# Split operands for the statistics of the grouped norm in a hybrid SSD and pooling layer

**Profile.** The page is one execution under the profiler, slowest core; times in us unless marked ns, Lnnn a source line. Parts: engine busy times, 40 slices in busy tenths (PEclk is TensorE's granted clock), DMA queues, the critical chain, the costliest instruction groups (busy, mean ns, idle before and its releaser), DMA issues.

```text
span 982.9 us, 15859 instructions
## 1 busy us (share of the span) xinstructions
PE 973.9 (99%) x6353; PEld 874.8 (89%) x6353; DVE 755.4 (77%) x921; ACT 481.0 (49%) x670; POOL 204.0 (21%) x172
## 2 busy tenths in 40 slices
PE   9999999999999999999999999999999999999997
PEld 8999889998999878878788888899988999889986
DVE  6888478985698788765579796798956899568964
ACT  6655235552355556564445653555532555325543
POOL 1012002220032222222063461201300223002321
PEclk9999999999999999999999999999999999999999
DMA  9525304552143343434443132263451335413412
GB/s 270 150 62 159 112 24 119 139 151 86 42 112 86 86 128 87 133 97 117 144 139 100 58 93 86 78 159 87 134 153 58 87 102 153 132 43 87 118 34 86
DMA packets 192368, 105.46 MB, mean 107 GB/s; under 512 B 4100, under 2 KB 189608, under 8 KB 192296
## 3 DMA queue, kind: packets, MB, share of 16 engines
q1 hardware_dynamic: 191624, 103.40, 37.7%
q10 hardware_dynamic: 672, 1.05, 0.3%
HBM read 102.30 MB, written 2.13 MB: 106 GB/s over the span
## 4 chain that ended last, share of the span: by engine, by line
PE 97%; DVE 1%; ACT 1%; issue 1%; DVEq 0%; POOL 0%; POOLq 0%
PE bank L1704 12%; PE bank L1702 12%; PE bank L1703 12%; PE bank L1617 8%; PE bank L1619 8%; PE bank L1618 8%; PE bank L1722 8%; PE bank L1721 8%; PE bank L1720 8%; PE bank L1625 7%; PE bank L1863 1%; PE bank L1870 1%; PE bank L1850 0%; PE bank L1760 0%; PE bank L1963 0%
## 5 line engine op out<-in xcount | busy, mean ns | idle before, releaser
L612 POOL TENSOR_TENSOR post<-post,rstd 128x256 f32<-128x256 f32 x57 | 93.1, 1633 | 514.9 <-DVE post L1143 514.9
L1703 PE MATMUL bank<-tlo,w_hi_part 128*128 128x256 f32 x608 | 167.8, 276 | 0.0
L1704 PE MATMUL bank<-thi,w_lo_part 128*128 128x256 f32 x608 | 167.8, 276 | 0.0
L1702 PE MATMUL bank<-thi,w_hi_part 128*128 128x256 f32 x608 | 167.8, 276 | 0.0
L1053 DVE TENSOR_TENSOR w_lo_part<-w_raw,w_hi_part 128x1024 fp32r<-128x1024 f32 (+1 forms) x102 | 129.8, 1273 | 18.4 <-ACT w_hi_part L700 16.1
L1720 PE MATMUL bank<-acthi,w_hi_part 128*128 128x512 f32 x340 | 132.7, 390 | 0.0
L1722 PE MATMUL bank<-acthi,w_lo_part 128*128 128x512 f32 x340 | 132.3, 389 | 0.0
L1721 PE MATMUL bank<-actlo,w_hi_part 128*128 128x512 f32 x340 | 132.3, 389 | 0.0
L1702 PE MATMUL bank<-xfhi,w_hi_part 128*128 128x256 f32 x418 | 115.6, 277 | 0.0
L1703 PE MATMUL bank<-xflo,w_hi_part 128*128 128x256 f32 x418 | 115.5, 276 | 0.0
L709 ACT ACTIVATE w_hi_part<-w_raw 128x1024 fp32r<-128x1024 f32 x76 | 80.3, 1057 | 71.8 <-PE bank L1704 36.8
(11 more groups left out here) (287 smaller groups left out, 2107.8 us busy)
## 6 DMA issues: line engine op xcount, KB each, us to landing
w_raw<-in_ffn_w_gate SPq DMA_DIRECT2D x42, 512.0 KB, 4.1
w_raw<-in_ffn_w_up SPq DMA_DIRECT2D x42, 512.0 KB, 5.3
w_raw<-in_ffn_w_down SPq DMA_DIRECT2D x32, 512.0 KB, 5.2
w_raw<-in_w_in SPq DMA_DIRECT2D x29, 512.0 KB, 3.9
w_raw<-in_w_out SPq DMA_DIRECT2D x16, 512.0 KB, 3.8
w_raw<-in_ffn_w_down SPq DMA_DIRECT2D x16, 384.0 KB, 4.2
decay<-acs_rows SPq DMA_DIRECT2D x16, 256.0 KB, 4.5
out<-xtok SPq DMA_DIRECT2D x4, 512.0 KB, 2.6
```

Source lines behind the costliest of these rows:

```text
L1702: pe.matmul(out, w, hi, start=opens and e == 0 and k == 0, stop=False, skip_group_check=True)
L1703: pe.matmul(out, w, lo, start=False, stop=False, skip_group_check=True)
L1704: mm = pe.matmul(out, wl, hi, start=False, stop=end, skip_group_check=True)
```

**Timings so far.**

- time, median of 3 runs: 985.36 us (984.82 to 986.02)
- time of the profiled execution: 984.7 us
- its span: 982.9 us
- TensorE matmul (PE) busy: 973.9 us, 99%
- VectorE (DVE) busy: 755.4 us, 77%
- ScalarE (ACT) busy: 481.0 us, 49%
- GpSimd (POOL) busy: 204.0 us, 21%
- chain that ended last, by engine: PE 97%, DVE 1%, ACT 1%, issue 1%
- granted TensorE clock, mean: 0.999 of full speed

**Reference program.**

```python
def ssd_group(z, xbc, dt_raw, conv_w, conv_b, dt_bias, a_log, d_skip, ssd_norm):
    ...
    y = ssd_chunked_scan(xs, dt, A, Bh, Ch) + d_skip.astype(jnp.float32)[:, None] * xs
    yg = (y.reshape(b, s, SSD_DIM) * jax.nn.silu(z.astype(jnp.float32))).reshape(b, s, SSD_NGROUPS, -1)
    yg = yg * lax.rsqrt(jnp.mean(yg * yg, axis=-1, keepdims=True) + NORM_EPS)
    return (yg.reshape(b, s, SSD_DIM) * ssd_norm.astype(jnp.float32)).astype(z.dtype)
...
        x = x + jnp.concatenate([y_ssd, y_pool], axis=-1) @ w_out[i]
```

**Change tried.** For each of the two groups ScalarE now copies `cbuf` into a high part in fp32r format, and VectorE subtracts it from `cbuf` for the remainder. ScalarE also copies the ones into that format. TensorE makes two fp32r products for each group in place of one in plain fp32. ScalarE's new copies stand behind its last conversion ahead of the square roots; VectorE's subtractions stand behind its conversion in unit 2; TensorE waits for the remainders where it waited for the sums. The new tiles lie in places that `decay` and `sp2` used before.

```diff
--- before.py
+++ after.py
@@ -316,6 +316,7 @@
         decay = at("decay", o + 8192, [P, ROW_RING, S])
         sp2 = [[at(f"sp2{n}{k}", o + 8192 + 2048 * (2 * i + k), [P, S], F32R) for k in range(2)]
                for i, n in enumerate("hl")]
+        ones_r = at("ones_r", o + 16384, [P, P], F32R)
         splits = (sp0, sp1, sp2, sp0)
         dtfm = at("dtfm", o + 4096, [2 * LOW, S])
         acsT = at("acsT", o + 6144, [NC * HEADS, CH])
@@ -375,6 +376,7 @@
         sp_hi, sp_lo, pool_mm, pool_hi, pool_lo = (
             sem("sp_hi"), sem("sp_lo"), sem("pool_mm"), sem("pool_hi"), sem("pool_lo"))
         sz_ready, yg_ready, ysq_ready, ysum_own = sem("sz_ready"), sem("yg_ready"), sem("ysq_ready"), sem("ysum_own")
+        gsum_hi, gsum_lo, ones_split = sem("gsum_hi"), sem("gsum_lo"), sem("ones_split")
         grms_ready, grstd_ready, yn_ready = sem("grms_ready"), sem("grstd_ready"), sem("yn_ready")
         mix_hi, mix_lo = sem("mix_hi"), sem("mix_lo")
         tok_ready, tok_read = sem("tok_ready"), sem("tok_read")
@@ -977,6 +979,10 @@
                     convert(M + U_OUTP + j // 4 + RING)
             convert(M + U_OUTP + 2 + RING)
             convert(M + U_OUTP + 3 + RING)
+            act.activation(ones_r[:, :], ones[:, :], ACT.Copy).then_inc(ones_split, 1)
+            for g in range(GROUPS):
+                act.wait_ge(ysum_own, 2 + 4 * (g + 1))
+                act.activation(sp2[0][g][:, :], cbuf[:, g, :], ACT.Copy).then_inc(gsum_hi, 1)
             for g in range(GROUPS):
                 n = SC[f"stat{g}"]
                 act.wait_ge(scr_ready, n + 1)
@@ -1532,6 +1538,10 @@
                                                  in1=mixhi[:, cols(j)].bitcast(F32),
                                                  op0=ALU.mult, op1=ALU.subtract).then_inc(mix_lo, 1)
                 convert(M + U_OUTP + d + RING)
+                if d == 2:
+                    for g in range(GROUPS):
+                        dve.wait_ge(gsum_hi, g + 1)
+                        dve.tensor_tensor(sp2[1][g][:, :], cbuf[:, g, :], sp2[0][g][:, :].bitcast(F32), ALU.subtract).then_inc(gsum_lo, 1)
                 if d == 3:
                     for g in range(GROUPS):
                         dve.wait_ge(grms_ready, g + 1)
@@ -1971,9 +1981,11 @@
                          ready=(pool_lo, 0) if d == 0 else None, order=U_ORDER if d == 0 else None)
                 if d == 3:
                     for g in range(GROUPS):
-                        pe.wait_ge(ysum_own, 2 + 4 * (g + 1))
-                        pe.matmul(scratch(SC[f"stat{g}"])[:, :], ones[:, :], cbuf[:, g, :],
-                                  start=True, stop=True).then_inc(scr_ready, 1)
+                        pe.wait_ge(ones_split, 1)
+                        pe.wait_ge(gsum_lo, g + 1)
+                        bank = scratch(SC[f"stat{g}"])[:, :]
+                        pe.matmul(bank, ones_r[:, :], sp2[0][g][:, :], start=True, stop=False)
+                        pe.matmul(bank, ones_r[:, :], sp2[1][g][:, :], start=False, stop=True).then_inc(scr_ready, 1)
             for d in range(DK):
                 pe.wait_ge(x_ready, d + (2 * DK - 1))
                 products(PB[4 + d % 2][:, :], M + U_OUTS + d, 0, UB, *tiles_of(mixhi, mixlo, DK),
```

**Effect.** The kernel needs nearly the same time, 0.39% more.

| | before | after |
|---|---|---|
| time, median of 6 runs | 985.27 us (984.82 to 986.02) | 989.14 us (988.52 to 989.67) |
| ratio of the times | | 1.0039, 95% interval 1.0029 to 1.0049 |
| time of the profiled execution | 984.7 us | 989.37 us |
| its span | 982.9 us | 987.3 us |
| TensorE matmul busy | 973.9 us | 975.8 us |

The change makes the kernel slower by 3.9 us. 987.7 us was forecast, with a range of 986.6 to 988.9: the right direction, but too small a loss.

A forecast was written before the change was run, and what follows sets the result against it. TensorE, running products with no gap, was taken as the bound. Shorter products would save 0.8 us, but late operands would make TensorE go on 2.3 us later: 987.7 us, slower by 0.23%, range 986.6 to 988.9 us.

The forecast's parts named there:

- The shorter products save 0.8 us: At the statistics: removing 1.72 us of plain products and adding four rounded ones, 0.91 us, gains 0.8 us with operands ready.
- The operands come late: Ahead of the statistics: ScalarE's copies follow its conversion, which ends at 570.22 us; VectorE's remainders end near 571.9 and 572.5 us.
- The forecast's 2.3 us of delay: After the statistics: TensorE goes on at 573.15 us in place of 570.84, 2.3 us later.
- The four rounded products take 0.91 us, and TensorE then goes on as before: At the statistics: four products of 0.23 us each, 0.91 us in all, then TensorE goes on at 573.15 us.
- The later chain adds nothing and wins nothing back: Square root, reciprocal and normalised tiles move by about 1.7 us, less than TensorE itself, so no wait is added.
- The way to the other side: After the statistics: later waits of TensorE absorb its pause, and only the 0.8 us of shorter products counts, 984.6 us.
- The forecast's last step: End of the statistics: the second pair of rounded products runs from 572.8 us, and TensorE goes on at 573.15 us.

**Why the prediction was wrong: the direction held, the size missed the clock.**

The main cause of the measured 3.9 us is that TensorE has to wait for operands that ScalarE begins to make only after the unit ahead of the statistics is done. In the profiled execution TensorE stood still for 2.62 us, and about 1.5 us more were lost since its clock dropped to half behind that pause. Another 0.4 us went into the first product of each new pair, which was slow to start, and the shorter products gave back 0.8 us. "The stretch" below is the time from the end of that unit to the first product that reads the norm's result: 23.37 us before and 27.04 us with the change, 3.67 us more.

- **The shorter products save 0.8 us.** Right. With rounded products of operands that were ready long ahead, and so no wait, the stretch took 0.84 us less than before (984.74 us in all, against 985.22).
- **The operands come late, behind ScalarE's conversion of weights, its copies and VectorE's subtractions.** Right in the order, and somewhat too long: the last remainder ended at 573.00 us against 569.88 for the unit ahead, 3.12 us later, where 3.4 us was forecast (572.5 against 569.12). The forecast's 2.3 us of delay imply a pause of 3.1 us; it was 2.62 us. With the same copies and subtractions placed earlier in the order of both engines the pause fell to 1.23 us and the kernel took 986.35 us in place of 989.14.
- **The four rounded products take 0.91 us, and TensorE then goes on as before.** This is the step that failed. The four took 1.80 us, and five products of the next unit 0.43 us each in place of 0.23. The sum priced every product by rows of a TensorE that had not paused there, at its level of 2.4 GHz; behind the pause the granted clock was 0.50, its level of 1.2 GHz, from about 572.9 to 576.3 us. With the pause filled by products that nobody reads, the clock stayed at 1.00, and the kernel took 987.73 us in place of 989.14; with plain products behind the same pause it took 989.99 us, the clock fell all the same, and the four passes took 3.53 us in place of 1.72. It is the pause that takes the clock, not the form of the products. A smaller part of the same step has another source: with the pause filled, at full clock, the four still took 1.31 us, as the first of each pair took 0.47 and 0.37 us.
- **The later chain adds nothing and wins nothing back.** Right: the square roots began 2.0 us later (573.51 us against 571.53), the first product that needs the norm's result 4.4 us later, and from there to the end of the span this kernel, the one before and those of the four experiments all take 390.4 to 390.5 us.
- **The way to the other side (pause absorbed, 984.6 us)** didn't happen: the 3.67 us of the stretch are all in the span.

Set against the forecast's 2.3 us, the stretch has 0.5 us less of pause, 0.4 us more for the slow first products and 1.5 us more for the clock, which gives 3.7 us. That the pause was put too long hid a third of the missing clock, which was luck. The forecast's last step is also short by 0.1 us of its own: two products of 0.23 us from 572.8 us end at 573.26 and not at 573.15.

Corrected, the sum is 2.62 (pause) + 1.80 (four products) - 1.72 (the plain ones) + 0.97 (five products at half clock) = 3.67 us, which with 985.27 us gives 988.94 us; 989.14 was measured. No term of the forecast stood for the clock.

The Trainium skill, in "TensorE: Matmul & The Clock Gate", section "What's actually happening", says that a gate sets TensorE's clock by how busy the engine has been of late, at two levels of which the lower is half. The traces agree: 1.00, then 0.50 behind the pause of 2.62 us, then 1.00 again.

What stays open: whether such a pause takes the clock each time. It did in both traces with a pause of 2.6 us, but with the plain products behind the wait one execution of five took 988.68 us at a mean clock of 0.999, where the others took 989.90 to 990.33 us at 0.997. Nor is the last part of the difference isolated: the medians of all changed kernels lie 0.2 to 0.4 us above what their stretch accounts for. In the profiled executions the stretch begins at 569.09 to 570.27 us, while TensorE's instructions ahead of it are the same in all six. Most of that comes from the first 10 us of the kernel: the first product of `x0hi` with `w_lo_part` starts at 9.23 us before and at 9.79 us with the change, 0.56 of the 0.76 us by which the stretch begins later. That is far from anything that the change touches, and it is within the intervals.

**What to carry to other kernels.**

On a TensorE that otherwise never stands still, a wait can cost more than its length: price a pause of some 2.6 us as the pause plus the products behind it at half clock, here 1.5 us. The shorter pause of 1.23 us did not cost the clock; no run shows where between the two it begins to. Before a product is made cheaper by preparing its operands, read where the engines that prepare them stand in their own order; an operand that hangs on "the unit just done" comes too late by its whole chain. If such a wait can't be moved, products that nobody reads can hold the clock, as 2.45 us of them did here, ending 0.19 us before the first product with real operands.

**What the runs showed of the hardware.**

- A pause of TensorE of 2.62 us was followed by a granted clock of 0.50 for about 3.4 us, in both kernels that were traced with it; one of 1.23 us left it at 1.00. In the kernel with the change the clock fell some 0.4 us after work had begun again, in that with plain products just ahead of it (0.96 in the last 2.5 us of the pause, 0.50 behind).
- A plain product of 128x512 took 0.86 us in a stream (1.72 us for two) and a rounded one 0.23 us, so that two rounded ones are cheaper than one plain; at half clock the plain one took 1.77 us and the rounded one 0.43 us.
- A VectorE subtraction of 128x1024 and a GpSimd addition of 128x512 that overlapped took 2.25 and 1.29 us where the addition began first, and 1.23 and 2.23 us where the subtraction did.
